# A decoder step on one core: blocks of features for x, a branch ahead of the first turned rows, and a gather that skips empty places

### Which function is being tuned?

```python
def hier_moe(x, norm_g, w_rg, b_rg, w_re, b_re, w_gate, w_up, w_down):
    h = rms_norm(x, norm_g)
    lg = h @ w_rg + b_rg                  # 4 groups
    g_sel = argmax(lg)
    le = h @ w_re + b_re                  # 16 experts, 4 of the chosen group
    top_v, top_i = lax.top_k(le_g, 2)     # two experts for each token
    y = zeros_like(x)
    for e in range(16):                   # D = 1024, EXPERT_FF = 512
        he = silu(h @ w_gate[e]) * (h @ w_up[e])
        y = y + gates[..., e:e + 1] * (he @ w_down[e])
    return y
```

### What does the change do?

x changes its order: feature `d` now lies on partition `d % 128`, block `d // 128` (`(k p)`), while h for the gated MLP and for the experts' gate and up products keeps the old order. That touches:

- `w_out`, `w_o` and the turns of x take contiguous columns.
- The weights `w_q` and `w_kv` are loaded by blocks of rows; a piece stays 2 KB.
- ACT's copy of the rows of h (L696) reads PSUM with a stride of 8 and writes runs of 64, which puts the rows in the experts' order. `rows_of` and `y_half` become contiguous.
- The four norm gains are loaded as rows (8 x 128 each), turned by one transpose on PE and copied by DVE. The router weights are loaded after the last layer-norm gains, straight into `wr`, in 4,096 pieces of 16 and 64 bytes, and multiplied in place (two instructions instead of four).

The empty places get row number 511, beyond the table. The gather has a bound and skips such rows; so POOL first clears the 128 places with a memset and waits for it. In the head the memset comes after the store of the rows, since the places share their memory. The row of zeros is gone.

The flag is read before `turn_rows(0, 0)` and before the first copies on ACT and DVE, which move into the way of the pairs; the other way loads h anew and turns it itself.

```diff
-        h_rows = [nc.dram_tensor(f"h_rows{l}", [T + 1, D], F32).ap() for l in range(2)]
+        h_rows = [nc.dram_tensor(f"h_rows{l}", [T, D], F32).ap() for l in range(2)]
...
-            return yr[0:n, t, :].rearrange("q (p k) -> q k p", k=KT)[:, 4 * half:4 * half + 4, :]
+            return yr[0:n, t, 512 * half:512 * (half + 1)]
...
-            return dr[:, :, 64 * half:64 * half + 64], PB[4 + half][:, :].rearrange("q (p k) -> q k p", k=KT)
+            return dr[:, 4 * half:4 * half + 4, :], PB[4 + half][:, :].rearrange("q (k p) -> q k p", k=4)
...
-                pool.dma_start(gains[:, i, :], g.rearrange("(p k) -> p k", k=KT)).then_inc(g_load, 16)
+                pool.dma_start(gain_rows[KT * (i - 1):KT * i, :], g.rearrange("(k p) -> k p", k=KT)).then_inc(g_load, 16)
...
+            pool.wait_ge(g_load, 16 * (SMALL_LOADS))
+            pool.wait_ge(ws_kept, 4)
+            for l in L2:
+                for name, lo, n in (("moe_w_rg", 0, NGRP), ("moe_w_re", NGRP, NE)):
+                    pool.dma_start(wr[:, l, :, lo:lo + n], a[name][l].rearrange("(k p) n -> p k n", k=KT)).then_inc(g_load, 16)
...
                 def gather(i, b):
-                    pool.wait_ge(owner_made[l], i + 1)
                     if i >= 2:
                         pool.wait_ge(turned[l], 2 * i - 2)
+                    nc.gpsimd.memset(gr[:, b, :], 0.0).then_inc(cleared, 1)
+                    pool.wait_ge(cleared, 1 + l * NPAIR + i + 1)
+                    pool.wait_ge(owner_made[l], i + 1)
                     pool.indirect_dma_start(gr[:, b, :], None, h_rows[l],
-                                            bass.IndirectOffsetOnAxis(row_of[b][:, 0:1], 0)).then_inc(gr_load[l][b], 16)
+                                            bass.IndirectOffsetOnAxis(row_of[b][:, 0:1], 0),
+                                            bounds_check=T - 1, oob_is_err=False).then_inc(gr_load[l][b], 16)
...
-                    nc.scalar.activation(hr[0:n, t, 512 * half:512 * (half + 1)], PB[4 + i % 4][0:n, :], ACT.Copy)\
+                    nc.scalar.activation(hr[0:n, t, :].rearrange("q (k p) -> q k p", k=KT)[:, :, 64 * half:64 * half + 64],
+                                         PB[4 + i % 4][0:n, :].rearrange("q (p k) -> q k p", k=KT), ACT.Copy)\
...
-                    last = mm(PB[j % 2][:, 0:T], slot(c // 4, 4)[:, c % 4, j:D:KT], vT[:, c, :],
+                    last = mm(PB[j % 2][:, 0:T], slot(c // 4, 4)[:, c % 4, j * P:(j + 1) * P], vT[:, c, :],
...
                 keep_clock(12)
-                turn_rows(0, 0)
                 pe.wait_ge(many_set, l + 1)
                 flag = pe.value_load(many[P - 1:P, 0:1], min_val=0, max_val=T)
                 with pe.If(flag > LIMIT):
...
+                    turn_rows(0, 0)
                     pair(0, False, None)
...
-                    last = mm(PB[j % 2][:, 0:T], slot(W_O[h // 4], 4)[:, h % 4, j:D:KT], aT[:, h, :],
+                    last = mm(PB[j % 2][:, 0:T], slot(W_O[h // 4], 4)[:, h % 4, j * P:(j + 1) * P], aT[:, h, :],
```

88 lines of the change are left out of this document (48 added, 40 removed).

### What does the profiler show before the change?

One profiled execution on the slowest core, in us unless ns is written; L12 is line 12 of the kernel. 1 busy time (PEld: TensorE's weight loads), 2 busy tenths in 40 slices (PEclk: granted clock), 3 DMA queues, 4 the chain that ended last, 5 costly groups with the idle time before them and its releaser, 6 DMA issues.

```text
span 1061.9 us, 12543 instructions
## 1 busy us (share of the span) xinstructions
PE 956.0 (90%) x4274; PEld 552.2 (52%) x4274; DVE 389.7 (37%) x1827; ACT 160.5 (15%) x400; POOL 51.3 (5%) x81
## 2 busy tenths in 40 slices
PE   6999999985999989998999899667997999989997
PEld 5888889964344443344443334334875344434334
DVE  2144540042122221123797846886033122222114
ACT  2102010021000000002323220223221100000001
POOL 4100000020000000000000000000011000000000
PEclk9999999995999989999998999667896999989999
DMA  9903636045799999999769989998433999999991
GB/s 361 387 19 113 219 128 276 0 194 210 290 400 426 418 423 420 416 422 391 312 239 332 404 336 410 411 410 357 195 137 110 361 397 424 426 420 419 421 410 45
DMA packets 62495, 331.48 MB, mean 312 GB/s; under 512 B 5272, under 2 KB 5480, under 8 KB 52056
## 3 DMA queue, kind: packets, MB, share of 16 engines
q1 hardware_dynamic: 56752, 312.56, 73.3%
q0 software_dynamic: 4784, 15.83, 4.1%
q10 hardware_dynamic: 896, 2.30, 0.6%
HBM read 324.14 MB, written 6.53 MB: 311 GB/s over the span
## 4 chain that ended last, share of the span: by engine, by line
PE 79%; DVE 11%; DMA 4%; issue 4%; ACT 2%; SPq 0%; ACTq 0%; DVEq 0%; POOLq 0%
PE bank L1183 21%; PE bank L970 11%; PE bank L1209 10%; PE bank L1264 6%; PE bank L1024 6%; PE bank L1164 4%; DVE ring L1710 4%; PE bank L1415 3%; DMA ring<-in_moe_w_gate 2%; PE bank L1379 2%; DVE xT L1654 2%; PE bank L1281 1%; PE bank L1095 1%; PE bank L965 1%; PE bank L1240 1%
## 5 line engine op out<-in xcount | busy, mean ns | idle before, releaser
L1183 PE MATMUL bank<-ring,arena 128*64 128x512 f32 x1024 | 241.7, 629 | 26.4 <-issue 26.1
L1183 PEld LDWEIGHTS bank<-ring,arena 128*64 128x64 f32 x1024 | 82.8, 145 | 182.1 <-issue 181.0
L970 PE MATMUL bank<-arena,ring 128*128 128x264 f32 x512 | 120.7, 394 | 0.1
L1209 PE MATMUL bank<-ring,arena 128*64 128x512 f32 x512 | 113.4, 595 | 2.0 <-ACT arena L733 2.0
L1710 DVE CUSTOM_DVE_ANT_0 ring<-ring,bank 128x128 f32<-128x128 f32 x512 | 110.8, 280 | 9.2 <-PE bank L1281 7.8
L970 PEld LDWEIGHTS bank<-arena,ring 128*128 128x128 f32 x512 | 97.0, 193 | 16.4
L1661 DVE TENSOR_TENSOR arena<-arena,bank 128x512 f32<-128x512 f32 x16 | 11.0, 688 | 256.0 <-PE bank L1183 256.0
L1264 PE MATMUL bank<-ring,arena 128*128 128x512 f32 x192 | 93.3, 636 | 1.2 <-ACT arena L840 1.2
L1209 PEld LDWEIGHTS bank<-ring,arena 128*64 128x64 f32 x512 | 36.2, 137 | 68.0 <-issue 65.5
L1164 PE MATMUL bank<-arena 128*128 128x264 f32 x256 | 63.4, 393 | 1.8 <-ACT arena L738 1.7
L1264 PEld LDWEIGHTS bank<-ring,arena 128*128 128x128 f32 x192 | 37.1, 202 | 52.1 <-issue 49.1
(11 more groups left out here) (242 smaller groups left out, 815.1 us busy)
## 6 DMA issues: line engine op xcount, KB each, us to landing
ring<-in_moe_w_gate SPq DMA_DIRECT2D x32, 2048.0 KB, 20.7
ring<-in_moe_w_up SPq DMA_DIRECT2D x32, 2048.0 KB, 17.3
ring<-in_moe_w_down SPq DMA_DIRECT2D x32, 2048.0 KB, 14.3
ring<-in_cache_k SPq DMA_DIRECT2D x64, 512.0 KB, 8.4
ring<-in_cache_v SPq DMA_DIRECT2D x64, 512.0 KB, 6.8
ring<-in_a_w_in SPq DMA_DIRECT2D x7, 2048.0 KB, 34.8
ring<-in_a_w_out SPq DMA_DIRECT2D x4, 2048.0 KB, 8.3
ring<-in_w_kv SPq DMA_DIRECT2D x4, 2048.0 KB, 16.4
```

Of the source, the lines that this page charges most:

```text
L970: return mm(bank[:, 0:T], slot(base + k // 2, 2)[:, k % 2, j * P:(j + 1) * P], hT[:, k, :], start=(k == 0), stop=(k == KT - 1))
L1183: last = mm(bank[64 * e:64 * e + 64, :], hg[:, int(odd), k, CAP * e:CAP * (e + 1)], slot(base + e, KT)[:, k, :], start=(k == 0), stop=(k = ...
L1209: last = mm(PB[4 + half][64 * e:64 * e + 64, :], heT[:, f, CAP * e:CAP * (e + 1)], slot(down[0] + e, FT)[:, f, 512 * half:512 * (half + 1) ...
```

### What were the times without the change?

| what | value |
|---|---|
| median of 3 runs | 1061.68 us |
| lowest to highest | 1058.78 to 1062.27 us |
| profiled execution, its own time | 1063.6 us |
| its span, first to last instruction | 1061.9 us |
| PE / DVE / ACT / POOL busy | 90% / 37% / 15% / 5% |
| DMA | 331.48 MB, mean 312 GB/s |
| mean granted clock | 0.928 |

### Did it help?

New time over old: 0.984, so faster.

| | before | changed |
|---|---|---|
| median of 4 runs each | 1061.97 us | 1044.57 us |
| lowest to highest | 1058.78 to 1064.86 | 1040.96 to 1047.59 |
| profiled execution, its own time | 1063.6 us | 1046.14 us |
| mean granted clock | 0.928 | 0.941 |

The ratio is 0.984 (95% interval 0.981 to 0.987): 17.4 us faster. The forecast was 1040 us, range 1034 to 1050.

A forecast was written before the change was run, and what follows sets the result against it. Strided weight loads were taken to pace the output products, DMA bytes the mixtures, and chains of small steps their heads. Terms -6.1, -4.0, -1.5, -1.7, -7.6, -0.8 sum to -21.7 us: 1063.6 to 1041.9, median 1040, range 1034 to 1050.

The forecast's parts named there:

- w_out: Output products of layer 0 (L1024): contiguous columns make 256 matmuls faster, -6.1 us; other end nothing.
- w_o: Output product of the attention (L1415): contiguous columns make 128 matmuls faster, -4.0 us; ends 0 and 4.6.
- First head: Start of the first mixture: branch under the gather wait -2.0, memset +1.1, lighter gather -0.6; together -1.5 us.
- Second head: Start of the second mixture: branch runs under queued unread products, memset fits in the wait for the owners; -1.7 us.
- the end of +0.9: Second head's other end: branch starts only when the array is empty, so L1183 starts at 818.4, +0.9 us.
- The gathers of the loop: Six gathers a layer in the DMA-bound stretch, 0.64 us back each: -3.8 us a layer, -7.6 both; ends 0 and double.
- POOL's queue at half its share: Sign for the gathers: 4.1 MB fewer on POOL's queue if right, the same share as before if wrong.
- shorter waits for up weights: Sign in the mixture: PE's waits for up weights fall below 2.02 us if the forecast is right.
- The router weights: Loads into `wr` behind the last layer-norm load: covered before the first router product, 0; rival that they come late, chance 0.05.
- the bound of 11 us for a load with full queues: Price for the router weights from a load of 1024 pieces of 512 bytes: 172 ns a piece on an engine.
- The copies: Copies out of PSUM (L696, L738, L1680): gaining or losing the stride of eight costs and gains nothing, 0.
- The output: End of the kernel: ACT's copies become contiguous, 597 for 1104 ns, so stores start earlier; -0.8 us, ends -0.5 and -1.5.

The follow-up runs named there:

- again: The changed kernel with only an empty line added, run as a kernel of its own; median 1043.51 us, ratio 0.983 to the kernel before.
- strided: The changed kernel with the `w_out` and `w_o` products reading every eighth column of the weights again; median 1053.31 us, ratio 0.993 to before.
- allrows: The changed kernel with empty places reading a row of zeros again, memsets kept; median 1051.90 us, ratio 0.992 to before.
- keep8: The changed kernel with 8 instead of 12 unread products behind the owners (`keep_clock`); median 1047.36 us, ratio 0.986 to before.
- norows: The changed kernel with the loop's gathers (pairs 2 to 7) fetching at most one row; median 1040.82 us, ratio 0.981 to before.
- flaglast: The changed kernel with the flag read after the first turned rows and copies again, as before the change; median 1050.89 us, ratio 0.990 to before.

### Why was the prediction right, and where it was not?

The time lay inside the range and the change was faster, by the mechanisms named. Of 21.7 us forecast 17.4 came (20.0 in the span of "again"'s profile). Term by term:

- **`w_out`: -6.1, measured -4.93** (66.52 us, within 0.01, in all eleven profiles with contiguous `w_out`); that it is the stride is shown by strided. The step that was mis-sized is "five groups like the one of 7.96 us, which becomes 7.12". They became 7.32, and the first 96 became 21.56 and not 21.36. That is 0.2 us for each group that follows a wait of its own; L970 has it as well: before has groups of 32 of 7.12 us in the middle of a row of products, and of 7.32 behind a wait (51.04 and 116.72 in its chain):

```profile
51.04 7.12 PE bank L970 x32
...
116.72 7.32 PE bank L970 x32
```

  I had taken the spacing from the middle of a long group. By my estimate from the groups of 96 and 32, those of before have 239 ns a product and 0.3 us a group, those after 222.5 ns and 0.2 us.
- **`w_o`: -4.0, measured -4.3, -3.6 and, in others, -5.3.** Groups 3.76 in place of 3.56, the same 0.2, so 1.9 us where I gave 2.9; but the first 48 took 11.94 in place of 14.30, 2.4 us less where I gave 1.1. Strided has 11.83 there, so that part isn't the stride; the length of this group at the low clock differs from profile to profile. That the sum is right is luck.
- **First head: -1.5, measured -1.9 to -2.1.** Memset 1.8 us against 1.1: its own 0.95 was right; the wait for a semaphore that POOL itself sets costs 0.86, where I had added 0.1. Counted from the start of the head the gather was issued 1.4 us later. It landed 1.3 us sooner after its issue, against 0.6, and this is not shown to be the skipped rows: over the kernels with the memset it scatters from 3.4 to 4.8 us, and allrows with all its rows has 4.4, before 5.2. The gap ahead of the first pair fell by 2.0, as forecast. Right in sum, in part by luck.
- **Second head: -1.7, measured -0.3 and -0.5.** The step that failed is "it does the latter while the array still has 24 slow products in its queue. Then the turns start at 814.1". From the issue of the gather L1183 was to start at 7.2 us; its successor L1197 started at 8.6 and 8.5. Of the 1.4 and 1.3 us, 0.97 and 0.53 are the new gap ahead of the turns, 0.25 and 0.5 are unread products that ended later (5.20 us for 24 in place of 4.89, in the changed kernel), and the rest is small. So it was neither the full cover that I took nor the end of +0.9. The branch was not carried out under the queued products from the landing on: the fetch ahead of the turns started only 0.6 to 2.4 us before these products ended, and the turns 2.4 to 3.1 us after it (section keep8). The Trainium skill (Runtime: NRT & Kernel Launch, section Instruction fetch mechanics) says that a taken branch to a target outside the two loaded pages has to wait for a DMA fetch of the target page. The trace agrees by these times, and in that the fetches moved with the branch (q8 above). They now go beside the gathers, which have 31% of the engines' time in that stretch; whether that lengthens them was not settled.
- **A cost that I had not: the first pair's clock.** In the changed kernel's profile stretch I is 1.7 us longer, since the products of the first pair ran at half clock. In "again" and four other kernels without an edit there it isn't (7.12), and in mixture 1 the first pair was slow before the change as well (16.6 us). So it is not shown to be a cost of the change; it comes and goes between profiles of kernels that differ in nothing there.
- **The gathers of the loop: -3.8 a layer, measured -1.9 and -3.4** (means of eight profiles). The step that was mis-sized is "each gets 0.64 us of all engines back": 512 KB cost 0.7 to 0.9 us of time there, not 1.3. My ends were 0 and double; the value I took was the share of the engines' time. The bytes were about right in sum and not by layer: 48% forecast, 43 and 60% gone. The sign "POOL's queue at half its share" held (3.3% to 1.7%), while the other, shorter waits for up weights, didn't: the four longest "issue" waits in the chain of the first mixture are 3.42, 2.39, 1.79 and 1.55 us in the changed kernel and 3.33, 2.53, 2.02 and 1.79 before.
- **The router weights: 0, as forecast.** 4,096 pieces landed in 3.4 to 3.8 us, against the bound of 11 us for a load with full queues. The first router product (by the sum's own 1.9 us due at 178.4, not at 177.9) started at 176.26 without a wait. The Trainium skill (DMA: Bandwidth & Descriptors, section Specifications) says that the engine reads, changes and writes back under 512 bytes. The trace does not count the pieces: the four loads are 64 packets of 1,024 and 4,096 bytes. A packet of 64 pieces of 64 bytes took 0.35 to 0.93 us (two took 1.7), one of the layer-norm load beside it, with the same bytes, mostly 0.16. So in its direction what the Trainium skill says holds; the price, some 10 ns a piece by my estimate from these packets, is far from the 172 ns that I had bounded it by. The rise of the packets under 512 bytes from 5272 to 6184 is not theirs but that of the skipped rows: allrows has 5241 and norows 6948.
- **The copies: 0, as forecast.** ACT's copy L696 takes 592 ns before, in order, and after, with the stride (now L704); L738, now in order (L745), takes 597 ns as before.
- **The output: -0.8, measured -0.6** (K of "again", which has the same slow last group as before). The strided write of 1104 ns became one of 594.

So the terms were 1.2, 1.3 and 2.3 us too large (`w_out`, second head, the gathers by the means), and the head and `w_o` about right. The medians of the three experiments that take a part back, 9.3, 7.9 and 6.9 us, add up to 24, more than the change gave; each has 3 us of scatter, so the sizes above are those of the stretches. What is left between profiles and medians is the scatter of A, I, K and of the attention (F from 270 to 277 us).

### What carries over to other kernels?

Price a faster weight load by a group that follows a wait of the same kind, and not by the spacing in the middle of a long run; each group here kept 0.2 us that no load sets. Price bytes that are taken off a saturated DMA by time measured with and without them: here they were worth half to three quarters of their bytes over the rate. A branch that is moved beside queued work was hidden only in part here. What runs at half clock in one profile may run at full clock in the next of the same kernel, so profile twice before giving it a cause, and read the stretch up to the next load that waits, not the gap alone.

### What did the runs show that I had not expected?

- Weight loads of 128x128: 190 ns in order, 204 with every second column, 323 with every fourth, 334 with every eighth. The step lies between two and four.
- The target of the branch starts 2.4 to 3.2 us after the last 16 KB packet of the instruction queue ahead of it, in twelve of thirteen kernels.
- A wait of POOL for a semaphore that its own memset sets takes 0.86 us after the memset's end (0.77 to 0.86 in three gathers of the heads), nearly as long as the memset.
- The first 64 products of a pair take 15.1 to 16.9 us where they begin at or near half clock (19.25 in flaglast), against 13.95 at full. In mixture 2 both come in kernels that differ in nothing there.
- 512 KB beside the big loads cost 0.6 to 1.1 us of time, and less than 1.25 each time.
